# Sample attention in quarters of pages, one quarter per prompt head, with the scores kept in SBUF and one softmax over all keys

## The diff under test

The eight stages become four, `("c", 0), ("c", 1), ("d", 0), ("d", 1)`, each over all 16 pages. A stage is divided into parts, eight for c and four for d, of two and four pages. A score part and, later, a value part stand behind a head's work in one step each: c scores at steps 6 to 13 and 23 to 30, c values at 16 to 23 and 33 to 40, d scores at 41, 43, 45, 47 and 57, 59, 61, 63, d values at 50 to 56 and 66 to 72, every second step. A part's scores are copied from PSUM to SBUF by ScalarE (`part_copy`) into `p_s` (first 1024 keys) and `p_s2`; VectorE takes the part's maximum from there; one exponential over each half follows (steps 14, 31, 48, 64). A part's blocks are transposed one step before its value part (`part_turn`), and ScalarE puts them into a place for five blocks (`part_place`). The weights and the merge of halves go; ScalarE applies the sum's reciprocal as it copies the output (`part_out`). The heads' outputs no longer alternate with a second bank: bank 0 holds the stage's sum over all its parts, bank 1 every head's output and the search's count. Index keys of the second half are taken at step 4, the sample search starts at step 6. A d page's keys and values are loaded apart.

```diff
-PER = {"ik": 8, "ck": 2, "cv": 2, "d": 4}
+PER = {"ik": 8, "ck": 2, "cv": 2, "dk": 4, "dv": 4}
...
-        stages = [(kind, g, c) for kind in ("c", "d") for g in range(2) for c in range(2)]
+        stages = [("c", 0), ("c", 1), ("d", 0), ("d", 1)]
+
+        def quarters(s):
+            return 8 if stages[s][0] == "c" else 4
+
+        parts = [(s, q) for s in range(4) for q in range(quarters(s))]
...
+            for what in (kind + "k", kind + "v"):
+                loads += [(what, s, q, j) for q in range(quarters(s)) for j in range(4)]
...
-        INDEX_AT, SUM_AT = {1: 0, 5: 1}, {2: 0, 6: 1}
-        SCORE_AT = {8 + 8 * s: s for s in range(4)} | {42 + 8 * (s - 4): s for s in range(4, 8)}
-        VALUE_AT = {12 + 8 * s: s for s in range(4)} | {46 + 8 * (s - 4): s for s in range(4, 8)}
+        INDEX_AT, SUM_AT = {1: 0, 4: 1}, {2: 0, 5: 1}
+        SAMPLE_FROM = 6
+        begin, pace = [6, 23, 41, 57], [1, 1, 2, 2]
+        SCORE_AT = {begin[s] + pace[s] * q: (s, q) for s, q in parts}
+        EXP_AT = {begin[s] + pace[s] * (quarters(s) - 1) + 1: s for s in range(4)}
+        TURN_AT = {begin[s] + pace[s] * (quarters(s) + q) + (pace[s] == 1): (s, q) for s, q in parts}
+        VALUE_AT = {i + 1: x for i, x in TURN_AT.items()}
...
+            released[(kind + "k", s, q)] = (s_done, u_no[("part", s, q, 0)] + 1)
+            released[(kind + "v", s, q)] = (sv_done, part_no[(s, q)] + 1)
...
+                        src = a["pool_d"][bass.ds(page * P, P), 0:P] if kind == "dk" else a["pool_d"][bass.ds(page * P, P), P:2 * P]
+                        eng.dma_start(ring[:, n % RC, i * P:(i + 1) * P], src).then_inc(slot_in[n % RC], 16)
...
+            def part_copy(n):
...
+                act.wait_ge(s_done, n + 1)
...
+                nc.scalar.activation((p_s, p_s2)[half][:, c0:c0 + w], ps_s[:, region(n):region(n) + w], ACT.Copy).then_inc(scopied, 1)
+
+            def part_softmax(s):
+
+                act.wait_ge(smax_done, s + 1)
+                for half, w in ((0, 1024), (1, RW)):
+                    x = (p_s, p_s2)[half][:, 0:w]
+                    nc.scalar.activation(x, x, ACT.Exp, bias=sst[:, s, 8:9],
+                                         accum_out=sst[:, s, 9 + half:10 + half]).then_inc(sexp_done, 1)
...
+            def part_maximum(s, q):
+                half, c0, w = piece(s, q)
+                dve.wait_ge(scopied, part_no[(s, q)] + 1)
+                link(nc.vector.tensor_reduce(sst[:, s, q:q + 1], (p_s, p_s2)[half][:, c0:c0 + w], AX.X, ALU.max))
+                if q == quarters(s) - 1:
+                    nc.vector.tensor_reduce(sst[:, s, 8:9], sst[:, s, 0:quarters(s)], AX.X, ALU.max, negate=True).then_inc(smax_done, 1)
+                    dve.wait_ge(smax_done, s + 1)
...
@@ (TensorE's loop)
                 if i in INDEX_AT:
...
+                if i in VALUE_AT:
+                    part_values(*VALUE_AT[i])
+                if i in TURN_AT:
+                    part_turn(*TURN_AT[i])
                 if i in SCORE_AT:
-                    stage_scores(u_no[("stage", SCORE_AT[i], 0, 0)])
-                if i in VALUE_AT:
-                    stage_out(VALUE_AT[i])
+                    part_scores(u_no[("part",) + SCORE_AT[i] + (0,)])
```

More of the change, by code:

```diff
@@ L1748, in attention @@
             if i in SCORE_AT:
-                units.append(("stage", SCORE_AT[i], 0, 0))
+                units.append(("part",) + SCORE_AT[i] + (0,))
         u_no = {u: n for n, u in enumerate(units)}
@@ L1782, in attention @@
                 outs.append((m, hd))
-            if i in VALUE_AT:
[L1784 to L1787, removed]
+            if i in TURN_AT:
+                s, q = TURN_AT[i]
+                turn_list.append(("part", s, q, PAST // quarters(s) // P))
+                if q == quarters(s) - 1:
+                    turn_list.append(("tail", s, 0, 1))
             for m, part in OUT_AT.get(i, []):
@@ L1791, in attention @@
         out_no = {x: n for n, x in enumerate(outs)}
[L1792 to L1795, removed]
         head_no = {x: n for n, x in enumerate(steps)}
[L1798 to L1808, removed]
+        released = {}
+        for s, q in parts:
+            kind = stages[s][0]
+            released[(kind + "k", s, q)] = (s_done, u_no[("part", s, q, 0)] + 1)
+            released[(kind + "v", s, q)] = (sv_done, part_no[(s, q)] + 1)
         for c in range(2):
@@ L1948, in sample_total, with part_scores @@
                 mm.then_inc(stotal, 1)
[L1950 to L1954, removed]
+            def part_scores(n):
+                _, s, q, _ = units[n]
+                kind, g = stages[s]
+                o, last = region(n), q == quarters(s) - 1
                 region_free(n)
-                tail = slice(1024, 1024 + KL)
                 if kind == "d":
@@ L1963, in stage_scores @@
                                   start=True, stop=False, skip_group_check=True)
-                    for q in range(2):
+                    if last:
                         for j in range(4):
[L1966 to L1970, removed]
@@ L1971, in stage_scores @@
-                    if c:
-                        for j in range(4):
[L1973 to L1995, removed]
@@ L2018, in values, with part_turn @@
                     v = v_c[0:kw, b, hd * P:(hd + 1) * P] if hd < 4 else v_d[0:kw, b, :]
-                    mm = pe.matmul(ps_o[0:r, bank[n], 0:P], a_t[0:kw, j % 2, b, 0:r], v, start=(b == 0), stop=(b == nblocks(m) - 1))
+                    mm = pe.matmul(ps_o[0:r, 1, 0:P], a_t[0:kw, j % 2, b, 0:r], v, start=(b == 0), stop=(b == nblocks(m) - 1))
                 mm.then_inc(o_done, 1)
[L2022 to L2028, removed]
+            def part_turn(s, q):
+                half, c0, _ = piece(s, q)
+                pe.wait_ge(sexp_done, 2 * s + half + 1)
+                for what, i, b0, nb, kw in (("part", q, 0, PAST // quarters(s) // P, P), ("tail", 0, 8, 1, KL))[0:1 + (q == quarters(s) - 1)]:
+                    t = t_no[(what, s, i)]
```

232 lines of the change are left out of this document (110 added, 122 removed).

## The computation

```
mask = kpos <= qpos
s = einsum('bqhcd,bshcd->bhcqs', qc, kc2) * DC**-0.5          # differential: two maps a head
p = softmax(where(mask, s, -inf));  a = p[:, :, 0] - lam * p[:, :, 1]
oc = rms_norm(einsum('bhqs,bshe->bqhe', a, vc), g_c) * (1 - lam_init)
score = einsum('bqh,bqhs->bqs', wi * H_I**-0.5, relu(sc))      # indexer
_, idx = top_k(where(mask, score, -inf), n_sel)                # n_sel = 256
sd = einsum('bqhd,bqnd->bqhn', qd, take(kd, idx)) * DH_D**-0.5
od = einsum('bqhn,bqnd->bqhd', softmax(where(valid, sd, -inf)), take(vd, idx))
```

## Where the time went without the edit

| | |
|---|---|
| three runs, us | 4329.22, 4319.24, 4311.86 (median 4319.24) |
| the profiled execution's own time, us | 4314.62 |
| its span, us | 4313.0 |
| busy: PE, PEld, DVE, ACT, POOL | 84%, 68%, 47%, 24%, 21% |
| mean granted clock of TensorE | 0.876 of full |

### Profiler output for the unedited kernel

How to read it: one execution, slowest core, us unless ns; L and a number is a source line. 1 busy time by engine, 2 the same in 40 slices (tenths; PEclk the granted TensorE clock), 3 DMA queues, 4 the chain that set the end, 5 groups by cost and what they waited for, 6 DMA issues and landing times. The chain is left out here.

```text
span 4313.0 us, 51621 instructions
## 1 busy us (share of the span) xinstructions
PE 3611.5 (84%) x18417; PEld 2948.6 (68%) x18417; DVE 2018.8 (47%) x3454; ACT 1045.1 (24%) x1871; POOL 916.2 (21%) x854
## 2 busy tenths in 40 slices
PE   4988889968699999997997666665776969999998
PEld 4666666656699998885774324433344769999886
DVE  2244441225555553445454856768211555555343
ACT  2122222224211112332222212212223421111233
POOL 0000000003244443331111111010200324444332
PEclk6999999978899999998996567765789989999999
DMA  1100000005111113552201133242311511111354
GB/s 55 53 23 30 30 31 30 31 16 170 65 44 44 48 44 95 156 153 68 75 24 30 60 112 123 78 157 79 118 40 40 181 60 44 44 44 48 108 163 140
DMA packets 143653, 318.38 MB, mean 74 GB/s; under 512 B 20777, under 2 KB 62810, under 8 KB 143470
## 3 DMA queue, kind: packets, MB, share of 16 engines
q1 hardware_dynamic: 121198, 261.22, 19.1%
q0 software_dynamic: 15360, 44.06, 3.1%
q10 hardware_dynamic: 6912, 10.77, 0.8%
HBM read 287.49 MB, written 28.47 MB: 73 GB/s over the span
## 5 line engine op out<-in xcount | busy, mean ns | idle before, releaser
L57 PE MATMUL f_ps<-h,f_w 128*128 128x384 f32 (+1 forms) x2112 | 689.7, 327 | 27.0 <-POOL f_w L1270 27.0
L58 PE MATMUL f_ps<-h,f_w 128*128 128x384 f32 (+1 forms) x2112 | 687.7, 326 | 0.0
L59 PE MATMUL f_ps<-h,f_w 128*128 128x384 f32 (+1 forms) x2112 | 685.6, 325 | 0.0
L57 PEld LDWEIGHTS f_ps<-h,f_w 128*128 128x128 f32 x2112 | 397.7, 188 | 27.3 <-POOL f_w L1270 27.3
L58 PEld LDWEIGHTS f_ps<-h,f_w 128*128 128x128 f32 x2112 | 398.6, 189 | 0.0
L59 PEld LDWEIGHTS f_ps<-h,f_w 128*128 128x128 f32 x2112 | 398.2, 189 | 0.0
L387 DVE TENSOR_TENSOR d_w<-d_w 128x1024 fp32r<-128x1024 f32 x132 | 194.7, 1475 | 310.2 <-ACT d_w L326 308.7
L1268 POOL TENSOR_TENSOR f_w<-f_w,f_one 128x1024 fp32r<-128x1024 f32 x88 | 210.7, 2395 | 576.6 <-PE f_ps L59 563.7
L57 PE MATMUL d_psy<-d_w,d_l 128*128 128x512 f32 x792 | 310.7, 392 | 16.5 <-DVE d_w L387 16.5
L58 PE MATMUL d_psy<-d_w,d_l 128*128 128x512 f32 x792 | 309.8, 391 | 0.0
L59 PE MATMUL d_psy<-d_w,d_l 128*128 128x512 f32 x792 | 309.7, 391 | 0.0
(11 more groups left out here) (444 smaller groups left out, 6347.4 us busy)
## 6 DMA issues: line engine op xcount, KB each, us to landing
d_w<-in_w_down SPq DMA_DIRECT2D x132, 512.0 KB, 3.6
f_w<-in_w_up SPq DMA_DIRECT2D x88, 512.0 KB, 3.6
r_w<-in_w_rec SPq DMA_DIRECT2D x16, 1024.0 KB, 5.7
a_ring<-in_pool_ck SPq DMA_DIRECT2D x64, 256.0 KB, 5.0
a_ring<-in_pool_ck POOLq DMA_DIRECT2D x64, 256.0 KB, 5.2
a_ring<-in_pool_cv SPq DMA_DIRECT2D x64, 256.0 KB, 5.1
a_ring<-in_pool_cv POOLq DMA_DIRECT2D x64, 256.0 KB, 5.4
r_w<-in_w_out_rec SPq DMA_DIRECT2D x24, 512.0 KB, 3.8
```

The lines of the kernel that those rows point to most:

```text
L57: pe.matmul(out, lhs[0], rhs[0], start=first, stop=False)
L58: pe.matmul(out, lhs[0], rhs[1], start=False, stop=False)
L59: return pe.matmul(out, lhs[1], rhs[0], start=False, stop=last)
```

## Forecast, written ahead of the run

It took a chain of TensorE, VectorE and ScalarE as the bound, with stages paid almost in full. Terms -138 + 49 - 2.5 + 11 - 11 = -91.5 us gave 4225 us; range 4180 to 4280.

## Timing with the edit

The edit saved 3.0% of the run time.

Over four runs each, the kernel before took 4322.49 us (4311.86 to 4329.22) and the changed kernel **4192.3 us** (4186.39 to 4200.65): ratio 0.9702, 95% interval 0.9675 to 0.973, faster by 130 us. The profiled executions took 4314.62 and 4186.39 us, with spans of 4313.0 and 4184.7, so the two traces differ by 128.3. The mean granted clock went from 0.876 to 0.891. One execution among all the experiments (of run 9) took 4858.85 us at a granted clock of 0.713 instead of 0.897, and stands in no ratio.

The account below looks back on a forecast made before the run.

Parts of the forecast that it names:

- rival (a): c parts all hide and VectorE sets every step; 5 of 33 us exposure stay, 4197 us; chance 0.20.
- What goes with the stages, 138 us: Steps 8 to 41: removing the c stages from eight steps saves 138 us, against neighbours' mean step times.
- What of the c parts shows, 49 us: Steps 6 to 40: 33 us exposed TensorE work, 8 for pages, 6.7 for maxima, 1 for ScalarE.
- the forecast's own case: Whole kernel: c parts partly exposed, 4225 us, band 4205 to 4250; chance 0.47.
- Steps 36 to 40, +8 for pages: Short last c steps: five quarters need about 28 us of refills where ordinary steps need 20.
- Index a step earlier, +11: Steps 1 and 4: TensorE waits for the second index keys' issues, VectorE behind; about 11 us, between 0 and 15.
- d parts, -11: d stretch: parts alternate score bank halves and save 5 us wait per score stage, at half the stages; -25 to +10.
- The d loads at nothing: d stretch: loads doubled to 256 DMAs of 64 KB cost nothing, 128 issues per queue taking 141 of 275.2 us.
- rival (d): d stretch: the load queue is the bound, 64 more issues per queue show 70 us, 4295; 0.17 shared with nothing-hides.
- (b): c parts: TensorE bounds every step, all 99 us show, 66 more, 4291; 0.17 shared with the d-queue rival.
- (c): End of VectorE's step: every part chains through copy, maximum and next maximum, +37 us, 4361; chance 0.09.
- (e): Parts still wait for pages, blocks only cut finer; 70 of 92 us come back, 4295 to 4330; chance 0.07.

Follow-up runs that it names:

- run 9: Changed kernel with second-half index keys back at step 5 and the second c stage's value parts at steps 32 to 35: 4171.15 us, ratio 0.9662.
- Run 5: Kernel before with only the first two of each block's four c page quarters loaded and used again, same matrix work: 4229.23 us, ratio 0.9802.
- run 2: Changed kernel with second-half index keys back at step 5, their sum at 6, sample search from 7: 4183.91 us, ratio 0.9695.
- Runs 3 and 4: Changed kernel without three of four heads' score and one of two pages' value products in c parts, 4191.84 us; with c products doubled, 4211.86 us.
- Run 6: Changed kernel with the second c stage's eight value parts at steps 32 to 35, two a step, not 33 to 40: 4178.62 us, ratio 0.968.
- Run 7: Changed kernel with the first d stage begun at step 48, a part every step, not at 41 every second step: 4189.07 us, ratio 0.9708.
- run 1: The changed kernel once more, unedited, as the mark for the other runs' traces: 4193.02 us, ratio 0.9708 to the kernel before.

## Afterwards

### Why the prediction was right, and which of its terms were not

The direction and the range held: 4192 lies in 4180 to 4280. So did the main mechanism, that blocks are paid in full by the chain and parts mostly are not: the time left the stretch of the c stages, steps 8 to 41. The size was 130 us by medians, 121 by the two firm stretches, where the terms summed to 91.5. 4192 lies outside the forecast's own band, 4205 to 4250; it is in the range because the range was drawn down to 4180 to hold rival (a).

- **What goes with the stages, 138 us: right.** Steps 8 to 41 now take 459.3 us; the 34 steps without any stage were put at 337.2 + 116.6 = 453.8. Run 5 shows that the blocks' waits for pages, 91 us, are two thirds of it. The 116.6 are means of neighbours, which no run has measured.
- **What of the c parts shows, 49 us: the step that failed.** Measured is 459.3 - 453.8 = 5.5, and with the 2.5 for merges 8. By stretches against the bases: step 8 -0.4, 9 to 11 +1.4, 12 to 31 -10.9 (275.7 for 286.6), 32 to 35 -1.5, and 36 to 41 +16.9. The prediction put some 22 us of TensorE's exposure and ten of the sixteen maxima (4.2 of the 6.7) into steps 12 to 31, and those steps became shorter. Of the 10.9, 4.5 is measured in steps that held no stage before (214.2 to 209.7); the rest hangs on the neighbours' means. The 5.2 us for the score parts of steps 6 and 7 did not show either: with the index keys back in their place (run 2) the two steps take 26.8 us, for 26.2 in the kernel before. The prediction judged the room from the 0.85 us of the earlier trace rows, in a step with a granted clock of 0.57, and took that clock as given. The parts changed it: over steps 12 to 31 the granted clock was 0.70 before and is 0.81 now. The scores of such a step went from 2.93 to 1.78 us a group, so the room grew with the work put into it. Runs 3 and 4 show this the other way about: in steps 9 to 35 the clock was 0.71 with less work, 0.74 with the parts and 0.80 with twice the work; 38.9 us of products less changed 2.0 us of time, twice the products cost 15. This is rival (a), to which the text gave 0.20 and 4197: it happened, and the forecast's own case did not.
- **Steps 36 to 40, +8 for pages: the size and the cause were off.** Of the 16.9 in steps 36 to 41, 2.8 fall in step 41, which holds the first d part, so 14.1 are left for steps 36 to 40. The waits for pages there are 1.3 us in all; 251 GB/s came in without being late. The cost is TensorE's own work on five value parts and the d part, busy 31.2 of 39.8 us, in steps where VectorE has 14.2. Run 6 shows it from the other side. Within the sum the sharing out was wrong: too much for the steps with cover, too little for the ones without.
- **Index a step earlier, +11: right.** TensorE waited 10.69 us and VectorE 14.30; the changed kernel was 14.2 us behind at step 5 and 11.1 at step 8, counted from step 0; run 2 took it back.
- **d parts, -11: no gain shown.** From step 41 on, the kernel before took 278.0 us and the changed one 277.1, 280.9 and 285.0 in three executions. Run 7 shows that the time hardly depends on where the parts stand. Whether the 5 us of wait per score stage were never there to be had, or came back at other steps, was not tried. The trace shows one place: the eight d parts' maxima waited 49.5 us in all for their copies, where the four stages' maxima had waited 21.8 for scores. The ring's products did not stay the same either: instructions on the ring's tiles from step 42 on were 15.5 us of TensorE and are 21.9:

```profile
2932.50:3204.00 271.50, 21.89 (x312) 9.72 (x312) 63.12 (x116) 0.86 0.21 57
```

- **The d loads at nothing: right.** Twice as many of half the size landed in 1.8 and 2.1 us (2.9 before), and TensorE waited for none of them from step 42 on. The median landing by queue, KB each:

```profile
a_ring<-in_pool_d SPq DMA_DIRECT2D x128, 64.0 KB, 1.8
a_ring<-in_pool_d POOLq DMA_DIRECT2D x128, 64.0 KB, 2.1
```

  So rival (d) falls. The fixed 2 us for each DMA that the prediction weighed stands in the Trainium skill (DMA: Bandwidth & Descriptors) in the section Anatomy of one DMA — SWDGE (gpsimd) path, and is given for DMAs issued from GpSimd. The landings here, 2.1 us from POOL's queue and 1.8 from SP's, are near it. It did not make the time, since the transfers of one queue overlap: SP sent 19 of these loads in 20.69 us, one every 1.09.
- **The other rivals.** (b), nothing hides: 38.9 us of products less changed 2.0 us. (c), a chain through every part: no maximum of a c part waited for its copy. Those of the d parts did, 49.5 us, but in a stretch where VectorE is busy 37.9 of 271.5 us, and it did not get longer by more than its executions differ. The price of (c) was also added up wrong: 37 us on the median of 4319.2 are 4356, not 4361. (e), waits stay: 1.5 us of page waits in steps 8 to 41, where 69.8 were.

The Trainium skill (TensorE: Matmul & The Clock Gate, section HAM oscillation), which the prediction named beside (a), has work parted by DMA waits fall back to the slow level. The granted clock in steps 8 to 41 did rise, from 0.67 to 0.76, but run 5 does not put this down to the waits: with the page waits taken away and the blocks left as they were it was 0.66. It rose where the work was spread over the ordinary steps.

Of the signs that the prediction named, the longest wait of VectorE in steps 8 to 41 is 6.8 us (under 10), the clock is above 0.67, and VectorE waited 14.30 us once at 2435 (about 13). The page waits at the end, put at 10 to 20 us, were 1.3.

### What to carry to other kernels

Work that stood as a block in this chain of three engines was paid with its loads' waits; the same work cut to one small piece a step, behind the engine that sets the step, was free here, and in the wide steps no longer when a step held two pieces. Put such pieces where another engine is the bound, and look for the steps where it is not: five more parts cost 3 us beside VectorE's tie passes, and 14 us in the short steps after. When idle time of an engine is to be filled, don't measure its room by how fast it runs while it idles.

### What was not expected of the hardware

- Taking work from TensorE gave only a part of its busy time back. Without 38.9 us of products in steps 9 to 35 it was busy 25.5 us less; the granted clock fell from 0.74 to 0.71 (0.69 to 0.63 in steps 24 to 35) and the time changed by 2.0 us. With the products doubled the clock rose to 0.78 in steps 24 to 35.
- Taking the waits for pages away did not raise the clock: 0.66 in run 5, 0.67 before.
- Beside the d heads the parts' products were slower than the stages' had been, 21.9 us for 312 instructions against 15.5 for 320. The score products took 846 ns each instead of 598 and the value products 331 instead of 274 (means, from step 42 on). In steps 43 to 47, which hold three score parts, the granted clock was 0.69 (run 1), against 0.88 over the whole stretch before. Why it was low there was not tried.
